# Up and down products from unrounded weights in two column tiles, gates all rounded, four more landing slots

### What does this kernel compute?

```python
D_MODEL = 1024; SEQ = 512; MEM_LEN = 256; CONV_WIDTH = 3
D_FF = 128 * (-(-(8 * D_MODEL // 3) // 128))        # 2816

def conv_glu_ffn(a, w_up, conv_w, conv_b, w_down):
    S = a.shape[1]
    g, u = jnp.split(a @ w_up, 2, axis=-1)
    gp = jnp.pad(g, ((0, 0), (CONV_WIDTH - 1, 0), (0, 0)))
    gc = conv_b + sum(conv_w[j] * gp[:, j:j + S] for j in range(CONV_WIDTH))
    return (jax.nn.silu(gc) * u) @ w_down

def reference(x, mem, ...):
    h = x
    for l in range(DEPTH):                            # DEPTH = 1
        h = h + hybrid_mixer(rmsnorm(h, g_mix[l]), ...)
        h = h + memory_cross_attention(rmsnorm(h, g_cross[l]), rmsnorm(mem, g_mem[l]), ...)
        h = h + conv_glu_ffn(rmsnorm(h, g_ffn[l]), w_up[l], conv_w[l], conv_b[l], w_down[l])
    return rmsnorm(h, g_final)
```

### Which lines change?

Three things are changed. All 20 up chunks and all 22 down chunks become `DIRECT`; all gate chunks are now cut. The up products and all but the last two down chunks are float32 products of the 64 own rows, the left 256 columns of the chunk into output rows 0 to 63 of a bank and the right 256 into rows 64 to 127. So `a2_hl` and `hid`, the packed operands, and the operations that filled them are gone, the two halves need no sum, and the turning of an up block takes two transposes in place of four. Four landing slots, `more_f`, lie over the space that the memory keys `km_h`, `km_l` leave; they join the ring at the third up chunk of the first block.

```diff
@@ -78,12 +78,11 @@
 DN_J = FT // 2
 DN_ORDER = [(j, half) for j in range(DN_J - 2) for half in range(2)] + \
            [(j, half) for half in range(2) for j in (DN_J - 2, DN_J - 1)]
-DN_MID, DN_END = [(1, half) for half in range(2)], [(DN_J - 1, half) for half in range(2)]
-DIRECT_GATES = [(0, 1, 2)] + [(0, 2)] * (NBLK - 3) + [(0,)] * 2
+DN_END = [(DN_J - 1, half) for half in range(2)]
 
 DIRECT = {kq_chunk("Q", 0, j) for j in range(KT // 2)} | {kq_chunk("Q", 1, j) for j in (2, 3)} | \
-         {WO0, WO0 + 2, WQ0 + 5} | {UP0 + 8 * b + kk for b in range(NBLK) for kk in DIRECT_GATES[b]} | \
-         {DN0 + DN_ORDER.index(e) for e in DN_MID + DN_END}
+         {WO0, WO0 + 2, WQ0 + 5} | {UP0 + 8 * b + 4 + kk for b in range(NBLK - 1) for kk in range(4)} | \
+         set(range(DN0, NW))
 
 
 def memv_chunk(c):
@@ -132,9 +131,11 @@
 MORE_V0 = RPOS[("w", WO0 + 8)]
 MORE_M = 4
 MORE_S0 = RPOS[("w", WQ0 + 6)]
+MORE_F = 4
+MORE_F0 = RPOS[("w", UP0 + 6)]
 MORE_M0 = RPOS[("w", UP0 + 12)]
 MORE_L0, MORE_P0 = MORE_M0 + MORE_M, MORE_M0 + MORE_M + 1
-SLOTS = RAW + MORE + 1 + MORE_M + 2
+SLOTS = RAW + MORE + 1 + MORE_F + MORE_M + 2
 
 
 def ring_slots():
...
@@ -622,6 +622,8 @@
                     sp.wait_ge(used, MEMV2 + 4)
                 if r == MORE_L0:
                     sp.wait_ge(xp_turned, 2)
+                if r == MORE_F0:
+                    sp.wait_ge(xs_done, 2)
                 if r == MORE_P0:
                     sp.wait_ge(ox_turned, 2)
                 if RING[r] in HALVED:
@@ -921,7 +923,7 @@
             def square_half(half, ready, n, rows, s, signal):
 
                 act.wait_ge(ready, n)
-                nc.scalar.activation((pr, g_tok, u_tok)[s][0:rows, half, :], h[0:rows, half * 512:(half + 1) * 512], ACT.Square,
+                nc.scalar.activation((pr, g_tok)[s][0:rows, half, :], h[0:rows, half * 512:(half + 1) * 512], ACT.Square,
                                      accum_out=halves[0:rows, s, half:half + 1]).then_inc(signal, 1)
 
             def on(c):
@@ -997,8 +999,6 @@
             gained_round(0, PJ[2], a2_turned, V_FFN, a2_f, a2_h, a2_full, a2_hi)
             square_half(1, h2_add, 2, TOK, 1, sq2)
             gained_round(1, YB, a2_turned, V_FFN, a2_f, a2_h, a2_full, a2_hi)
-            act.wait_ge(a2_hi, 2)
-            nc.scalar.activation(a2_hl[:, :, 0, :], a2_h[:, :, 0:OWN], ACT.Copy).then_inc(a2_packed, 1)
             on(XO0 + 6)
             on(XO0 + 7)
             act.wait_ge(rg_ready, 1)
...
@@ -1051,12 +1051,6 @@
                 act.wait_ge(g_conv, b + 1)
                 n = nf(b)
                 nc.scalar.activation(g_c[:, b % 2, 0:n, :], g_c[:, b % 2, 0:n, :], ACT.Silu).then_inc(g_silu, 1)
-
-            def hid_round(b):
-                act.wait_ge(hid_ready, b + 1)
-                k = slice(4 * b, 4 * b + (2 if b == 0 else 4))
-                nc.scalar.activation(hid[:, k, 0, :], hid_f[:, k, :], ACT.Copy).then_inc(hid_hi, 1)
-
 
             for b in range(NBLK + 1):
                 c = UP0 + 8 * b
@@ -1067,8 +1061,6 @@
                 if b:
                     newest_tap(b - 1)
                 on(c + 2)
-                if b >= 2:
-                    hid_round(b - 2)
                 on(c + 3)
                 if b < NBLK:
                     g_scale(b)
...
@@ -1422,8 +1415,6 @@
             cut_half(0, a2_hi, a2_f, a2_h, a2_l, a2_lo)
             h2_part(1)
             cut_half(1, a2_hi, a2_f, a2_h, a2_l, a2_lo)
-            dve.wait_ge(a2_lo, 2)
-            nc.vector.tensor_copy(a2_hl[:, :, 1, :], a2_l[:, :, 0:OWN]).then_inc(a2_packed, 1)
             dve.wait_ge(sq2, 2)
             nc.vector.tensor_tensor(ss[0:TOK, S_H2, 0:1], halves[0:TOK, 1, 0:1], halves[0:TOK, 1, 1:2], ALU.add)\
               .then_inc(sq2, 1)
@@ -1464,21 +1455,15 @@
                 n = nf(b)
                 o = hid_f[:, 4 * b:4 * b + n, :]
                 u_t = (PJ[1], SC[0])[b % 2]
+                gc = g_c[:, b % 2, 0:n, :]
                 dve.wait_ge(u_turned, b + 1)
                 if b < NBLK - 1:
-                    nc.vector.tensor_reduce(o, u_t[:, :].rearrange("p (f a t) -> p f t a", a=2, t=OWN), AX_X, ALU.add)                      .then_inc(u_sum, 1)
-                    dve.wait_ge(u_sum, b + 1)
-                    u = o
+                    u = u_t[:, 0:n * OWN].rearrange("p (f a t) -> p f a t", a=2, t=OWN)
+                    o, gc = (v.rearrange("p (a f) t -> p f a t", a=2) for v in (o, gc))
                 else:
                     u = u_t[:, 0:n * OWN].rearrange("p (f t) -> p f t", t=OWN)
                 dve.wait_ge(g_silu, b + 1)
-                nc.vector.tensor_tensor(o, g_c[:, b % 2, 0:n, :], u, ALU.mult).then_inc(hid_ready, 1)
-
-            def hid_cut(b):
-                k = slice(4 * b, 4 * b + (2 if b == 0 else 4))
-                dve.wait_ge(hid_hi, b + 1)
-                nc.vector.tensor_tensor(hid[:, k, 1, :], hid_f[:, k, :], hid[:, k, 0, :].bitcast(F32), ALU.subtract)\
-                  .then_inc(hid_lo, 1)
+                nc.vector.tensor_tensor(o, gc, u, ALU.mult).then_inc(hid_ready, 1)
 
             for b in range(NBLK + 1):
                 c = UP0 + 8 * b
@@ -1490,8 +1475,6 @@
                 if b == NBLK - 1:
                     last_u()
                 on(c + 4)
-                if b >= 2:
-                    hid_cut(b - 2)
                 for i in range(5, 8):
                     on(c + i)
                 if b:
@@ -1506,10 +1489,11 @@
             def add_packed(half):
                 t = h_half(half)
...
                 dve.wait_ge(used, NW - 3 + 2 * half)
-                nc.vector.tensor_tensor(t, (SC[1], PT[1])[half][0:OWN, :], t, ALU.add).then_inc(o_mid, 1)
-                dve.wait_ge(o_mid, 2 * half + 1)
+                nc.vector.tensor_tensor(t[:, 0:256], (SC[1], PT[1])[half][0:OWN, 0:256], t[:, 0:256], ALU.add)\
+                  .then_inc(o_mid, 1)
                 dve.wait_ge(o_part, half + 1)
-                nc.vector.tensor_tensor(t, t, o_low[0:OWN, half, :], ALU.add).then_inc(o_mid, 1)
+                nc.vector.tensor_tensor(t[:, 256:512], t[:, 256:512], o_low[0:OWN, half, 0:256], ALU.add)\
+                  .then_inc(o_mid, 1)
 
             def add_end(n):
 
@@ -1853,13 +1837,15 @@
             wom(7)
 
 
-            def own_rows(o, c, stationary, k0, first, last_k):
-
-                wh, wl = w_view(c, "T")
+            def own_rows(o, c, own, k0, first, last_k):
+
+                chunk_ready(pe, c)
+                w = entry(RPOS[("w", c)]).rearrange("p (k n) -> p k n", n=512)
                 for j in range(2):
                     k = k0 + j
-                    nc.tensor.matmul(o, stationary(k), wl[:, j, :], start=k == first, stop=False)
-                    ins = nc.tensor.matmul(o, stationary(k), wh[:, j, :], start=False, stop=k == last_k)
+                    for a in range(2):
+                        ins = nc.tensor.matmul(o[a * OWN:(a + 1) * OWN, 0:256], own(k), w[:, j, a * 256:(a + 1) * 256],
+                                               start=k == first, stop=k == last_k)
                 ins.then_inc(used, 1)
 
             def gates(b, kks):
@@ -1875,11 +1861,9 @@
                 c0 = UP0 + 8 * b + 4
                 if b >= 2:
                     pe.wait_ge(u_scaled, b - 1)
-                pe.wait_ge(a2_packed, 2)
+                pe.wait_ge(a2_full, 2)
                 for kk in kks:
-                    chunk_ready(pe, c0 + kk)
-                    own_rows((PT[1], YB)[b % 2][:, :], c0 + kk,
-                             lambda k: a2_hl[:, k, :, :].rearrange("p a t -> p (a t)"), 2 * kk, 0, KT - 1)
+                    own_rows((PT[1], YB)[b % 2], c0 + kk, lambda k: a2_f[:, k, 0:OWN], 2 * kk, 0, KT - 1)
 
             def nf(b):
                 return 4 if b < NBLK - 1 else LAST_F // P
@@ -1896,8 +1880,8 @@
                 pe.wait_ge(u_scaled, b + 1)
                 if b >= 2:
                     pe.wait_ge(hid_ready, b - 1)
-                for f in range(nf(b)):
-                    o = (PJ[1], SC[0])[b % 2]
+                o = (PJ[1], SC[0])[b % 2]
+                for f in range(2):
                     if b < NBLK - 1:
                         last = turn(o[:, f * P:(f + 1) * P], u_tok[:, b % 2, f * P:(f + 1) * P], P)
                     else:
@@ -1920,27 +1904,19 @@
                 k0 = 2 * j
                 if c < 2:
                     pe.wait_ge((g_scaled, u_scaled)[half], NBLK - 1)
-                if DN0 + c in DIRECT:
-                    apart = (j, half) in DN_END
-                    pe.wait_ge(hid_ready, k0 // 4 + 1)
-                    chunk_ready(pe, DN0 + c)
-                    w = entry(RPOS[("w", DN0 + c)]).rearrange("p (k n) -> p k n", n=512)
-                    o = (YB, PT[0])[half] if apart else (SC[1], PT[1])[half]
-                    parts = (slice(0, 256), slice(256, 512)) if apart and half else (slice(0, 512),)
-                    for f in parts:
-                        if f.start:
-                            o = PJ[1]
```

(44 more changed lines are left out.)

### Where does the old version spend its time?

One profiled execution on the slowest core, in us unless ns is written; L12 is line 12 of the kernel. 1 busy time (PEld: TensorE's weight loads), 2 busy tenths in 40 slices (PEclk: granted clock), 3 DMA queues, 4 the chain that ended last, 5 costly groups with the idle time before them and its releaser, 6 DMA issues.

```text
span 326.0 us, 4977 instructions; the slowest of 8 cores (323.0 to 326.0 us)
## 1 busy us (share of the span) xinstructions
PE 312.3 (96%) x1759; PEld 237.2 (73%) x1759; DVE 241.1 (74%) x454; ACT 207.9 (64%) x371; POOL 32.4 (10%) x69
## 2 busy tenths in 40 slices
PE   8698999999999999999999999999999999999990
PEld 6476387998887689999995775996555566665840
DVE  2634877854688656666679978877398999999985
ACT  3647357657562535445539593667599999998732
POOL 3003950010010202302100000000000000000000
PEclk9999999999999999999999999999999999999996
DMA  6899881421533372138396999999999999999901
GB/s 135 279 308 326 300 259 67 150 109 62 198 131 127 121 267 69 65 119 331 133 300 243 310 312 360 294 343 258 277 333 347 352 337 315 315 350 330 361 39 32
DMA packets 21573, 76.31 MB, mean 234 GB/s; under 512 B 2411, under 2 KB 2539, under 8 KB 21549
## 3 DMA queue, kind: packets, MB, share of 16 engines
q1 hardware_dynamic: 21469, 75.73, 70.6%
q0 software_dynamic: 80, 0.26, 0.3%
HBM read 75.72 MB, written 0.26 MB: 233 GB/s over the span
## 4 chain that ended last, share of the span: by engine, by line
PE 59%; DVE 21%; ACT 8%; DMA 6%; issue 3%; SPq 1%; ACTq 0%; DVEq 0%
PE bank L1562 16%; PE bank L1564 15%; PE bank L1563 15%; DVE w_l L549 12%; ACT w_h L543 4%; PE bank L1595 4%; DMA h<-own 3%; DMA raw<-stream 3%; PE bank L1606 2%; DVE g_c L1456 2%; PE bank L1669 1%; PE bank L1670 1%; PE bank L1861 1%; DVE k_l L1144 1%; SPq L630 1%
## 5 line engine op out<-in xcount | busy, mean ns | idle before, releaser
L549 DVE TENSOR_TENSOR w_l<-raw,w_h 128x1024 fp32r<-128x1024 f32 x49 | 60.4, 1250 | 14.1 <-ACT w_h L543 14.0
L543 ACT ACTIVATE w_h<-raw 128x1024 fp32r<-128x1024 f32 x49 | 50.0, 1049 | 3.6 <-PE bank L1564 2.7
L549 DVE TENSOR_TENSOR w_l<-more,w_h 128x1024 fp32r<-128x1024 f32 x36 | 43.0, 1218 | 5.7 <-ACT w_h L543 5.6
L543 ACT ACTIVATE w_h<-more 128x1024 fp32r<-128x1024 f32 x36 | 37.1, 1052 | 2.2 <-DMA more<-stream 1.5
L1562 PE MATMUL bank<-w_h,x_l 128*128 128x256 f32 x128 | 36.8, 288 | 0.0
L1564 PE MATMUL bank<-w_h,x_h 128*128 128x256 f32 x128 | 35.9, 280 | 0.0
L1563 PE MATMUL bank<-w_l,x_h 128*128 128x256 f32 x128 | 35.9, 280 | 0.0
L1562 PE MATMUL bank<-w_h,a_l 128*66 128x512 f32 x72 | 33.3, 462 | 0.2 <-DVE a_l L1339 0.2
L1564 PE MATMUL bank<-w_h,a_h 128*66 128x512 f32 x72 | 28.3, 393 | 0.0
L1563 PE MATMUL bank<-w_l,a_h 128*66 128x512 f32 x72 | 28.3, 393 | 0.0
L1562 PE MATMUL bank<-x_h,w_l 128*128 128x512 f32 x64 | 25.6, 399 | 0.0
(11 more groups left out here) (251 smaller groups left out, 733.9 us busy)
## 6 DMA issues: line engine op xcount, KB each, us to landing
raw<-stream SPq DMA_DIRECT2D x72, 512.0 KB, 8.7
more<-stream SPq DMA_DIRECT2D x44, 512.0 KB, 10.5
more_m<-stream SPq DMA_DIRECT2D x12, 512.0 KB, 13.8
k_s<-stream SPq DMA_DIRECT2D x5, 512.0 KB, 8.7
raw<-stream SPq DMA_DIRECT2D x6, 256.0 KB, 7.9
lg<-stream SPq DMA_DIRECT2D x3, 512.0 KB, 12.6
pr<-stream SPq DMA_DIRECT2D x3, 512.0 KB, 13.6
cst<-consts SPq DMA_DIRECT2D x1, 364.5 KB, 11.8
```

Of the source, the lines that this page charges most:

```text
L543: nc.scalar.activation(cut_slot(c)[0], entry(r), ACT.Copy).then_inc(rounded, 1)
L549: nc.vector.tensor_tensor(o_l, entry(r), o_h.bitcast(F32), ALU.subtract).then_inc(split, 1)
```

### How fast was the old version?

| | |
|---|---|
| time, median of 3 runs | 330.15 us (329.06 to 345.63) |
| the profiled execution's own time | 327.85 us |
| its span on the slowest core (all cores 323.0 to 326.0) | 326.0 us |
| PE busy, share of the span | 312.3 us, 96% |
| DVE busy | 241.1 us, 74% |
| ACT busy | 207.9 us, 64% |
| DMA queue q1 | 75.73 MB, 70.6% of the 16 engines' span |
| chain that ended last | PE 59%, DVE 21%, ACT 8%, DMA 6%, issue 3% |

### What happened to the run time?

Faster: a run takes 0.6% less time than it did.

The kernel after takes 328.0 us (median of 20 runs, 325.1 to 345.75) against 329.15 us before: a ratio of 0.994, 95% interval 0.9914 to 0.9965. That is 2 us; the forecast's 323 us lay 7 us under the 330.15 us of the page before. The highest times, around 345 us, come from executions in which two neighbouring cores ran at a lower clock (0.90 in place of 0.99); the ratio leaves them out. The profiled execution took 328.01 us, its slowest core 325.5 us.

The account below looks back on a forecast made before the run. Weight stream, VectorE and TensorE were taken as nearly level; with VectorE relieved, the last chunk lands near 307 us, TensorE ends about 310 instead of 316.3, gaining 6 us if it keeps up. Likeliest 323 us, range 316 to 334.

Parts of the forecast that it names:

- the last chunk landing 4 us earlier, at 307 us: End of the MLP's weight stream: the last chunk lands near 307 us instead of near 311, through four more slots.
- VectorE no longer limits: In the MLP: 27 of 51 cuts leave VectorE and ScalarE; VectorE had been busy 9.96 of 10 us late in the stage.
- Column tiles side by side, 0.86 to 1.1 us for a chunk: TensorE, 20 up and 20 down chunks: two column tiles run in parallel, 0.86 us each instead of 1.72, with some loss.
- the forecast's case for a slower kernel, 354 us: TensorE: column tiles take turns, 40 chunks cost 32 us more, about 354 us; slower by over 2% had chance 0.26.
- The forecast's price for TensorE, from 2 us less to 7 us more: TensorE, 40 up and down chunks: at 0.86 to 1.1 us each, from 2 us less to 7 us more than cut chunks.
- the 3.7 us from the gates: TensorE, gate chunks: rounding all of them saves 11 x 0.34 us, 3.7 us.
- Four more slots fill the dip in the stream, 3.5 us: Weight stream, 215 to 235 us, at 279 and 277 GB/s: four slots add 58 GB/s, 1.15 MB, worth 3.5 us.
- TensorE done two to three us behind the last landing, 6 us earlier than before: End of the MLP: TensorE finishes at about 310 us in place of 316.3, 6 us of gain if it keeps up.

### Why the forecast of 2% became 0.6%

The main cause: in the kernel after, the weight stream sets when the MLP ends, and the change left the stream as it was. The forecast had counted on the last chunk landing 4 us earlier, at 307 us, through four more landing slots; on the slowest core the transfers ended at 312 us in place of 311. 328.0 us lies within the stated range of 316 to 334 us, but not by the path that was forecast. With half the bytes of the down chunks and the same products the kernel took 322.4 us, 0.979 of before; with half of their products and the same bytes it stayed at 0.9957. That settles the stream against TensorE, though the chain of the kernel after gives 77% of the span to TensorE: most of that is a TensorE that has work waiting (it uses chunks at 430 GB/s where about 335 land), ahead of waits at the end.

In the kernel before, VectorE and TensorE ran level with each other, a little behind the stream. From the timelines of ScalarE, VectorE and TensorE on its slowest core (in brackets the wait before the group):

```profile
305.91 1.06 ACT L543 ACTIVATE w_h<-more 128x1024 fp32r<-128x1024 f32 x1 [1.02 <-DMA more<-stream]
308.94 3.49 DVE L549 TENSOR_TENSOR w_l<-more,w_h 128x1024 fp32r<-128x1024 f32 x3
310.30 0.47 PE L1861 MATMUL bank<-w_l,hid 128*128 128x512 f32 x1 [0.22 <-DVE w_l L549]
```

ScalarE waited for the landing of a chunk and had rounded it by 307.0 us; VectorE came to it 2 us later, and TensorE waited 0.22 us for that cut, its only wait from 295 us on. The last landing came at 311 us, and TensorE still had work until 318.6 us. The change took work off both engines, and that could bring only the distance from them down to the stream. This is read from the trace; no run changed the stream of the kernel before.

Point by point:

- **VectorE no longer limits: right.** Its busy time late in the stage fell from 9.96 to 0.97 of 10 us. It was worth little, since the transfers had run without a pause beside it.
- **Column tiles side by side, 0.86 to 1.1 us for a chunk: right, and near the low end.** They cost 0.90 us, against 1.72 us for the same float32 arithmetic in one tile and 0.92 us for the cut chunk. This was the doubt on which the forecast's case for a slower kernel, 354 us, rested, and it was the wrong place to doubt. The forecast's price for TensorE, from 2 us less to 7 us more, took all 40 chunks as cut before; two of the down chunks were not and had cost 1.72 us each. At 0.90 us the 40 chunks come to 2.4 us less (an estimate), and with the 3.7 us from the gates to 6 us less; with half of the down bytes TensorE did end 5.5 us earlier on the slowest core than before, 313.1 us against 318.6. The Trainium skill, "TensorEngine Tiling (Array Packing)", section "Key Properties", says that different tiles multiply in parallel; the trace agrees with the 0.90 us.
- **Four more slots fill the dip in the stream, 3.5 us: the step that failed.** At 215 to 235 us the rate rose from 278 to 302 GB/s, but at 205 to 215 us it fell from 320 to 289, because the issuing queue, which works in order, stood 5.4 us for the memory keys' last reader. With the slots alone left out, the eight cores' mean at 205 to 215 us was back at 319 GB/s (291 with them), and the time was the same (0.9937 without, 0.994 with). The sum was too high besides: in the second half of the dip the DMA engines of the kernel before were busy 0.99 of the time at 277 GB/s, so there no transfer was missing that a slot could have added; why they were slower there stays open. Later, with the queue full, more slots only wait longer: from issue to landing it was 16 to 19 us in place of 11 to 14 (medians from 180 us on), at the same rate from 235 to 265 us (341 GB/s after, 342 before).
- **TensorE done two to three us behind the last landing, 6 us earlier than before: wrong in both numbers.** Before, TensorE's last product ended at 318.6 us, not at the 316.3 that the forecast took from the last product of a cut chunk: the last chunk, uncut, comes behind it in two halves. After, on the slowest core, it took 6.2 us from the last wait for a landing on, since three chunks were still to multiply; at full clock these take 4.5 us, and the forecast gave no source for its two to three. The stream still put the second last chunk ahead of the third last, a head start for a cut that no longer happens; TensorE waited 2.6 us for the third last, the other landed and lay unused, and the clock fell to 0.50. With the last chunks in their order of use, one line, the wait was 0.2 us, the clock stayed at 1.00, and the kernel took 0.9872 of before.

So of the 7 us that TensorE's own work would allow (0.979), the change as made brought 2 (0.994). Some two more came back with the order of the last chunks, wait and clock together (0.9872), and the other three the stream kept.

What gain there was came from the time between the last landing and the end: no cut follows a landing any more, and TensorE has less left to do. In the profiled executions the mean span of the eight cores fell from 324.4 to 323.2 us although their streams ended about a microsecond later, on the mean as on the slowest core: from 295 to 312 us they still moved 293 GB/s in place of 271.

Why the stream has that rate is shown only in part. The cores did not slow for lack of issued transfers (DMA share 0.98 to 1.02 in each window from 235 to 305 us), and a core sped up when its neighbour was done. In the windows of the kernel after, core 4 first, then core 5:

```profile
303.00:305.00 2.00, 1.02 (x8) 0.48 (x8) 0.83 (x2) 0.38 (x1) 0.00 (x0) 1.00 0.99 328
305.00:307.00 2.00, 0.97 (x2) 0.38 (x3) 0.00 (x0) 0.00 (x0) 0.00 (x0) 0.77 0.39 160
307.00:309.00 2.00, 2.00 (x6) 0.62 (x5) 0.00 (x0) 0.00 (x0) 0.00 (x0) 0.50 0.00 0
```

```profile
303.00:305.00 2.00, 2.00 (x22) 1.35 (x20) 0.00 (x0) 0.00 (x0) 0.00 (x0) 1.00 1.03 299
305.00:307.00 2.00, 1.62 (x14) 0.65 (x10) 0.00 (x0) 0.00 (x0) 0.00 (x0) 1.00 0.93 358
307.00:309.00 2.00, 1.57 (x14) 1.01 (x15) 0.00 (x0) 0.00 (x0) 0.00 (x0) 1.00 1.02 416
```

Core 5 goes from 299 to 416 GB/s (the last column) as core 4 ends. Cores 2 and 6 show the same, at up to 418 and 422 GB/s, once cores 3 and 7 are done. This points to a limit that neighbours share, the rate in the body of the stage being what two streaming cores leave each other; it is not shown, as no run here had a pair with one core silent throughout. The Trainium skill, "HBM Reference", section "Specifications (TRN2)", says that the two cores of a pair share the bandwidth of their memory, and that a core alone gets well above its share; the rates of 328 to 342 GB/s together and 416 alone agree.

### What carries over to other kernels?

When several limits lie level, taking one away is worth only the distance to the next, so first ask which of them has a floor that the change doesn't touch: here the bytes still to come over the rate with a full queue. New buffers did not help this stream: ahead of their first use the queue stood still for their last user, and behind it the transfer engines were busy without a pause already; slots that the queue reaches without standing were not tried. And an order that was tuned around a step (here a head start for cutting) has to be looked at again when the step goes.

### What was not expected of the hardware?

Two products of 64 stationary columns into the two halves of a bank's rows ran side by side even as float32: 32 records of 256 columns in 3.60 us, the 0.90 us for a chunk named above.

The granted clock fell to 0.50, the lower of its two levels, on five of eight cores at the end of the kernel after, and on no core of the kernel before until its products were over; there TensorE had a single wait, of 0.2 to 0.3 us, on each core from 295 us on. It was not the wait alone. TensorE's timeline after, around the wait for the third last chunk, on core 2 and then on core 6:

```profile
309.43 1.08 PE L1847 MATMUL bank<-more_m,hid_f 128*64 128x256 f32 x8 [0.58 <-DMA more_m<-stream]
311.98 2.63 PE L1916 MATMUL bank<-more_m,hid_f 128*64 128x512 f32 x3 [1.46 <-DMA more_m<-stream]
...
316.27 1.89 PE L1916 MATMUL bank<-more_m,hid_f 128*64 128x256 f32 x8
```

```profile
309.87 1.08 PE L1847 MATMUL bank<-more_m,hid_f 128*64 128x256 f32 x8 [0.40 <-DMA more_m<-stream]
312.44 1.47 PE L1916 MATMUL bank<-more_m,hid_f 128*64 128x512 f32 x3 [1.49 <-DMA more_m<-stream]
...
315.04 1.89 PE L1916 MATMUL bank<-more_m,hid_f 128*64 128x256 f32 x8
```

Both waited 1.5 us. Core 2 lost its clock and needed 6.2 us from the landing to its last product, core 6 kept it and needed 4.5, so the lower clock cost 1.7 us; what decided between them stays open. With half of the down products left out TensorE worked in short stretches between landings, and the clock lay at 0.50 on all cores from 303 to 311 us: taking work off an engine that waits can make what is left of it slower.
